# Expert layer in fp32 products on four 32-column tiles, 96 slots, rows turned on VectorE

### What is the reference?

```python
def swiglu(x, wi, wo):
    a, b = jnp.split(x @ wi, 2, axis=-1)
    return (jax.nn.silu(a) * b) @ wo

def moe_swiglu(x, router_w, wi, wo):          # x (264, 1024), wi (8, 1024, 7168), wo (8, 3584, 1024)
    top_v, top_i = lax.top_k((x @ router_w).astype(jnp.float32), TOP_K)
    gates = jax.nn.softmax(top_v, axis=-1)
    dispatch = jnp.sum(jax.nn.one_hot(top_i, N_EXPERTS, dtype=jnp.float32) * gates[..., None], axis=-2)
    y = jnp.zeros_like(x)
    for e in range(N_EXPERTS):
        y = y + dispatch[..., e:e + 1].astype(x.dtype) * swiglu(x, wi[e], wo[e])
    return y
```

### Which lines change?

A step now has 96 slots, as three groups of 32. Weights and slots go to TensorE as they are, in fp32, with no split. Each matmul has 32 slots stationary and 448 (up) or 512 (down) weight columns moving, and writes 32 partitions of a PSUM bank; four of them in a row write the four quarters of the partitions. The host lays the weights out in 32 up chunks of 128x1792 and 14 down chunks of 128x2048, and the ring takes all 28672 columns of the weight area (16 up chunks or 14 down chunks). VectorE transposes hidden rows and the next expert's rows in blocks of 32x32, so that no transpose is left on TensorE in a step, and the halves of the hidden dimension are worked off in two blocks. At the end of a step VectorE joins the partial sums of two PSUM banks into the slots' output rows. The rows of the next expert are loaded by four DMAs in place of one. The constants, the ring, the loop bodies of every engine, cut to the core:

```diff
-C = P
+SG, SL = 3, 32
+C = SG * SL
 ROUNDS = -(-T // C)
 PW = 15
 PCOL = PW + SEQ + (PW + 1) * NS
@@ -57,14 +57,18 @@
 DSET = 2
 ARENA = DRAW * DCH + DSET * 2 * DCH
 WREG = 28672
-PERX = 42
-NUP, NDOWN = 28, 14
-XCH = 2048
-XRAW = 7
-XSET = 3
-assert PERX % XRAW == 0 and PERX % XSET == 0
-
-TURNED = {4 * f + 10: f for f in range(FE // 512 - 1)} | {32: FE // 512 - 1}
+FQ = FE // 8
+UCH = 4 * FQ
+XCH = 2 * D
+NUP, NDOWN = 4 * KD, KE // 2
+PERX = NUP + NDOWN
+RUP, RDOWN = WREG // UCH, WREG // XCH
+RSTART = WREG // 2
+assert RUP * UCH == WREG and RDOWN * XCH == WREG and NUP % RUP == 0 and NDOWN == RDOWN
+assert RSTART % UCH == 0 and RSTART % XCH == 0
+UP_SEM = [0, 1, 2, 3, 4, 5, 6, 14, 7, 8, 9, 10, 11, 12, 13, 15]
+LOADS = [3] * RDOWN + [2] * (RUP - RDOWN)
+EARLIER = [2, 2, 2, 2, 3, 3, 2] + [0] * 9
...
+        def up_of(c):
+            return cut(ring, (RSTART + c % RUP * UCH) % WREG, UCH)
+
+        def down_of(j):
+            return cut(ring, (RSTART + j * XCH) % WREG, XCH)
...
             def step(e, after, st):
-
-                for c in range(XSET, PERX):
-                    load(e, c, lambda: sp.wait_ge(s("w_lo"), st * PERX + (c - XRAW + 1)))
-                for c in range(XSET if after is not None else 0):
-                    load(after, c, lambda: sp.wait_ge(s("w_lo"), st * PERX + (PERX + c - XRAW + 1)))
+                for c in range(RUP, NUP):
+                    sp.wait_ge(s("w_used"), st * PERX + (c - RUP + 1))
+                    load_up(e, c)
+                for j in range(NDOWN):
+                    sp.wait_ge(s("w_used"), st * PERX + (NUP - RUP + ((j + 1) * XCH - 1) // UCH + 1))
+                    load_down(e, j)
+                for c in range(RUP if after is not None else 0):
+                    sp.wait_ge(s("w_used"), st * PERX + under(c))
+                    load_up(after, c)
...
             with pool.Fori(0, last_step) as st:
-                pool.wait_ge(s("gat_mm"), st + 2)
-                pool.dma_start(xrow, step_rows[bass.ds(st + 1, 1)].rearrange("a p n -> p (a n)")).then_inc(s("xrow_loaded"), 16)
+                pool.wait_ge(s("xs_ready"), st + 1)
+                following = step_rows[bass.ds(st + 1, 1)].rearrange("a (s p) n -> p (a s) n", s=SG)
+                for q in range(4):
+                    pool.dma_start(xrow[SL * q:SL * (q + 1)].rearrange("p (s c) -> p s c", s=SG), following[:, :, 2 * P * q:2 * P * (q + 1)])\
+                        .then_inc(s("xrow_loaded"), 16)
                 pool.wait_ge(s("y_out"), st + 2)
-                pool.dma_start(step_rows[bass.ds(st, 1)].rearrange("a p n -> p (a n)"), yslot).then_inc(s("y_stored"), 16)
+                pool.dma_start(step_rows[bass.ds(st, 1)].rearrange("a p n -> p (a n)"), yslot[0:C]).then_inc(s("y_stored"), 16)
                 pool.wait_ge(s("y_stored"), st * 16 + 32)
             pool.wait_ge(s("pos_mm"), 2)
...
             def expert(st, last):
-                for c in range(XSET, PERX):
-                    halve(c, st)
-                    if c % 4 == 0 and c // 4 - 1 < FCN:
-                        f = c // 4 - 1
-                        a.wait_ge(s("up_mm"), st * NUP + (4 * f + 2))
-                        if f >= 2:
-                            a.wait_ge(s("up_h"), st * FCN + (f - 1))
-                        a.activation(esil[f % 2], bank(2 * (f % 2))[:, :], ACT.Silu).then_inc(s("up_sil"), 1)
-                    if c in TURNED:
-                        f = TURNED[c]
-                        a.wait_ge(s("ht_mm"), st * FCN + (f + 1))
-                        a.activation(hTh[:, 4 * f * C:4 * (f + 1) * C], bank(4 + f % 2), ACT.Copy).then_inc(s("ht_hi"), 1)
-                    if c == NUP + 3 and last:
-                        a.wait_ge(s("pos_mm"), 2)
-                        a.activation(spread[:, :], PP[1][:, 0:384], ACT.Copy).then_inc(s("xt_hi"), 1)
-                    elif c == NUP + 3:
-                        a.wait_ge(s("gat_mm"), st + 3)
-                        slots()
+                for b in range(2):
+                    if b:
+                        a.wait_ge(s("up_h"), st * (2 * SG) + SG)
+                    a.wait_ge(s("w_used"), st * PERX + (16 * b + KD))
+                    for g in range(SG):
+                        a.activation(esil[g], bank(g)[:, 0:FQ], ACT.Silu).then_inc(s("up_sil"), 1)
...
+            def rows_out(st, last):
+                z1, z2 = bank(6), bank(7)
+                for h in range(2):
+                    v.tensor_copy(yslot[2 * SL:C, 512 * h:512 * (h + 1)], z2[64 * h:64 * h + SL, :]).then_inc(s("y_part"), 1)
+                for h in range(2):
+                    v.tensor_copy(yslot[0:2 * SL, 512 * h:512 * (h + 1)], z1[64 * h:64 * (h + 1), :])
+                    v.wait_ge(s("y_part"), st * 2 + (h + 1))
+                    half = yslot[2 * SL:C, 512 * h:512 * (h + 1)]
+                    ins_ = v.tensor_tensor(half, half, z2[64 * h + SL:64 * (h + 1), :], ALU.add)
+                    if last:
+                        ins_.then_inc(s("y_part"), 1)
+                    elif h:
+                        ins_.then_inc(s("y_out"), 1)
...
             def expert(st, last):
-                for c in range(XSET, PERX):
-                    halve(c, st * PERX + (c + 1))
-                    if c == 4 and last:
+                for b in range(2):
+                    n0 = SG * b
+                    v.wait_ge(s("w_used"), st * PERX + (16 * b + 16))
+                    if b:
+                        v.wait_ge(s("h_turned"), st * 2 + 1)
+                    for g in range(SG):
+                        v.wait_ge(s("up_sil"), st * (2 * SG) + (n0 + g + 1))
+                        v.tensor_tensor(hslot[g], esil[g], bank(SG + g)[:, 0:FQ], ALU.mult).then_inc(s("up_h"), 1)
+                    for g in range(SG):
+                        v.wait_ge(s("up_h"), st * (2 * SG) + (n0 + g + 1))
+                        at_ = g * KE * SL + b * FQ
+                        ins_ = v.transpose(hT[:, at_:at_ + FQ], hslot[g])
+                    ins_.then_inc(s("h_turned"), 1)
+                    if last and not b:
                         last_rows()
-                    if c % 4 == 2 and 0 <= c // 4 - 1 < FCN:
-                        f = c // 4 - 1
-                        v.wait_ge(s("up_sil"), st * FCN + (f + 1))
-                        v.wait_ge(s("up_mm"), st * NUP + (4 * f + 4))
-                        if f >= 2:
-                            v.wait_ge(s("ht_mm"), st * FCN + (f - 1))
-                        v.tensor_tensor(hslot[f % 2], esil[f % 2], bank(2 * (f % 2) + 1)[:, :], ALU.mult)\
-                            .then_inc(s("up_h"), 1)
-                    if c in TURNED:
-                        f = TURNED[c]
-                        v.wait_ge(s("ht_hi"), st * FCN + (f + 1))
-                        sl = slice(4 * f * C, 4 * (f + 1) * C)
-                        v.tensor_tensor(hTl[:, sl], bank(4 + f % 2), hTh[:, sl].bitcast(F32), ALU.subtract)\
-                            .then_inc(s("ht_lo"), 1)
-                    if c == NUP + 3 and not last:
-                        slots(st + 3)
-                    if last and c in (34, 37, 40):
-                        collect((c - 34) // 3, 0)
                 if last:
-                    for t in range(3):
-                        collect(t, 1)
+                    for j in range(2):
+                        for t in range(3):
+                            collect(t, j)
+                else:
+                    v.wait_ge(s("xrow_loaded"), st * 64 + 64)
+                    for g in range(SG):
+                        ins_ = v.transpose(xs[:, g * 2 * P:(g + 1) * 2 * P], xrow[:, g * 2 * P:(g + 1) * 2 * P])
+                    ins_.then_inc(s("xs_ready"), 1)
...
             def expert(st, last):
                 def up(c):
-                    f, g = c // 4, c // 2 % 2
-                    pe.wait_ge(s("w_lo"), st * PERX + (c + 1))
-                    w = [as_chunk(x[c % XSET][:, :], c) for x in (whi, wlo)]
-                    for k in range(4):
-                        kk = (c % 2) * 4 + k
-                        mm = split_product(bank(2 * (f % 2) + g), [x[:, kk * C:(kk + 1) * C] for x in (xsh, xsl)],
-                                           [x[:, k, :] for x in w], kk == 0, kk == KD - 1)
-                    mm.then_inc(s("up_mm"), 1)
-
-                def turn(f):
-
-                    pe.wait_ge(s("up_h"), st * FCN + (f + 1))
-                    if f >= 2:
-                        pe.wait_ge(s("ht_lo"), st * FCN + (f - 1))
-                    for x in range(4):
-                        mm = pe.transpose(bank(4 + f % 2)[:, x * C:(x + 1) * C], hslot[f % 2][:, x * P:(x + 1) * P], ident)
-                    mm.then_inc(s("ht_mm"), 1)
-
-                pe.wait_ge(s("xs_hi"), st + 2)
-                pe.wait_ge(s("xs_lo"), st + 1)
+                    b, k = c // 16, c % KD
+                    landed(st, UP_SEM[c % RUP], c // RUP)
+                    w = up_of(c)
+                    for g in range(SG):
```

(160 more changed lines are left out.)

149 lines of the change are left out of this document (55 added, 94 removed).

### What did one profiled run look like?

The page is one execution under the profiler, slowest core; times in us unless marked ns, Lnnn a source line. Parts: engine busy times, 40 slices in busy tenths (PEclk is TensorE's granted clock), DMA queues, the critical chain, the costliest instruction groups (busy, mean ns, idle before and its releaser), DMA issues.

```text
span 1657.9 us, 25160 instructions
## 1 busy us (share of the span) xinstructions
PE 1625.9 (98%) x9862; PEld 1409.6 (85%) x9862; DVE 1312.9 (79%) x1237; ACT 1055.3 (64%) x1009; POOL 59.8 (4%) x80
## 2 busy tenths in 40 slices
PE   8999999899999999999999999999999999999997
PEld 8989989899999998888788788788788788788885
DVE  7667788666665776788888888888888888888988
ACT  6466534454434535677876876877877777777775
POOL 0000040000000000200000000000000000000020
PEclk9999999999999999899999999999999999999999
DMA  6754286355545757799999999999999999999993
GB/s 262 279 214 172 81 297 225 123 191 183 187 159 175 291 212 287 304 396 354 390 365 355 392 359 360 382 370 361 389 362 356 393 363 353 396 355 366 368 371 153
DMA packets 74107, 495.25 MB, mean 299 GB/s; under 512 B 8456, under 2 KB 8712, under 8 KB 20656
## 3 DMA queue, kind: packets, MB, share of 16 engines
q1 hardware_dynamic: 65392, 460.71, 72.8%
q0 software_dynamic: 8640, 33.49, 5.5%
HBM read 465.92 MB, written 28.25 MB: 298 GB/s over the span
## 4 chain that ended last, share of the span: by engine, by line
PE 88%; DVE 5%; ACT 4%; issue 1%; DMA 1%; ACTq 0%; SPq 0%; DVEq 0%
PE PP L1779 77%; PE PP L2344 1%; ACT whi L902 1%; PE PP L2084 1%; PE PP L2094 1%; DVE dlo L375 1%; ACT dhi L369 1%; DMA ring<-in_mkv 1%; DVE wlo L1573 1%; PE PP L2319 1%; PE PP L1891 0%; ACT L902 0%; PE PP L1875 0%; PE PP L2224 0%; PE PP L1867 0%
## 5 line engine op out<-in xcount | busy, mean ns | idle before, releaser
L1573 DVE TENSOR_TENSOR wlo<-raw,whi 128x2048 fp32r<-128x2048 f32 x336 | 767.9, 2290 | 131.5 <-ACT whi L902 131.1
L902 ACT ACTIVATE whi<-raw 128x2048 fp32r<-128x2048 f32 x336 | 643.9, 1919 | 229.2 <-PE PP L1779 227.3
L1779 PE MATMUL PP<-whi,xsh 128*128 128x512 f32 x896 | 358.9, 401 | 1.9 <-DVE wlo L1573 1.0
L1779 PE MATMUL PP<-whi,xsl 128*128 128x512 f32 x896 | 354.7, 396 | 0.0
L1779 PE MATMUL PP<-wlo,xsh 128*128 128x512 f32 x896 | 354.6, 396 | 0.0
L375 DVE TENSOR_TENSOR dlo<-ring,dhi 128x2048 fp32r<-128x2048 f32 (+2 forms) x85 | 175.5, 2064 | 98.9 <-ACT dhi L369 98.7
L1779 PE MATMUL PP<-uh,dhi 128*128 128x264 f32 x736 | 214.7, 292 | 1.8 <-DVE dlo L375 1.1
L369 ACT ACTIVATE dhi<-ring 128x2048 fp32r<-128x2048 f32 (+2 forms) x85 | 147.1, 1730 | 107.1 <-PE PP L1779 83.5
L1779 PE MATMUL PP<-ul,dhi 128*128 128x264 f32 x736 | 210.5, 286 | 0.0
L1779 PE MATMUL PP<-uh,dlo 128*128 128x264 f32 x736 | 210.2, 286 | 0.0
L1779 PEld LDWEIGHTS PP<-whi,xsh 128*128 128x128 f32 x896 | 169.2, 189 | 44.4 <-DVE wlo L1573 5.2
(11 more groups left out here) (475 smaller groups left out, 1938.1 us busy)
## 6 DMA issues: line engine op xcount, KB each, us to landing
raw<-in_w_e SPq DMA_DIRECT2D x336, 1024.0 KB, 4.9
ring<-in_wi SPq DMA_DIRECT2D x22, 1024.0 KB, 4.8
ring<-in_a_in SPq DMA_DIRECT2D x18, 1024.0 KB, 4.8
slot_rows<-ring POOLq DMA_DIRECT2D x25, 512.0 KB, 16.1
ring<-in_wo SPq DMA_DIRECT2D x16, 704.0 KB, 4.0
ring<-in_mkv SPq DMA_DIRECT2D x8, 1024.0 KB, 4.8
ring<-in_a_out SPq DMA_DIRECT2D x8, 768.0 KB, 4.1
ring<-in_b_in SPq DMA_DIRECT2D x6, 1024.0 KB, 5.2
```

What stands on the lines that cost most here:

```text
L902: a.activation(whi[c % XSET][:, :], raw_of(c), ACT.Copy).then_inc(s("w_hi"), 1)
L1573: v.tensor_tensor(wlo[c % XSET][:, :], raw_of(c), whi[c % XSET][:, :].bitcast(F32), ALU.subtract)\
L1779: mm = pe.matmul(out, lhs[l], rhs[r], start=first and i == 0, stop=last and i == 2)
```

### How long did it take before?

| | us |
|---|---|
| median of three runs | 1651.32 |
| the profiled execution's own time | 1659.33 |
| span of its instructions | 1657.9 |
| TensorE matmul busy | 1625.9 (98%) |
| TensorE weight load busy | 1409.6 (85%) |
| VectorE busy | 1312.9 (79%) |
| ScalarE busy | 1055.3 (64%) |
| TensorE's share of the chain that ended last | 88% |

### What was expected?

The prediction took TensorE to bound the expert steps, with DMA just under it. From 1651 us it took 96 for eight steps and added 3 for start and end: 1558 us, range 1528 to 1610.

### Did it help?

Change in run time: -4.3%.

The changed kernel takes 1583.18 us (1581.81 to 1584.11, four runs), against 1651.39 us for the kernel before in the same runs: a ratio of 0.957, with a 95% interval of 0.955 to 0.960. It is 68 us faster.

A forecast was written before the change was run, and what follows sets the result against it.

The forecast's parts named there:

- The sum: Whole kernel: 1651 us before, minus 96 for eight steps, plus 3 for start and end, gives 1558 us.
- "at most" 2.12 columns per ns: Expert steps before the change: 258,048 column passes in a step of 121.5 us, 2.12 per ns at most.
- VectorE and ScalarE are off the path, and taking their work away buys nothing directly: Expert steps: both have slack (94.5 and 83 of 110 us), so removing all splitting from them buys nothing directly.
- The array work stays the same, and fp32 on four tiles passes at 2.39 columns per ns: Expert steps: 258,048 column passes before and after; four-quarter fp32 matmuls already in the kernel pass 2.39 per ns.
- A step takes 109.5 us: Expert steps: 108 us at that rate, 109.5 with chunk-border loss; a gain of 12 us a step, 96 in all.
- DMA stays just under TensorE, but could cost a few us a step: Expert steps: 44 MB weights and 0.8 MB rows take 106 us at 423 GB/s; a lower rate costs a few us.
- The end grows by about 5 us, the start saves 2: Kernel's ends: start loses some splitting, about 2 us saved; end gains joining of partial sums, about 5 us.
- An expert with 97 to 128 tokens could bring a second round of eight steps: Expert steps: strongest way to slower, some 870 us more, 2430 us; no own chance given, slower overall 0.06.

### Why was the prediction right, and the term that it missed?

The prediction was 1558 us, within 1528 to 1610; the kernel took 1583.18. The direction and the mechanism of the gain held. Of 93 us of forecast gain 68 came. The sum lacked a term of 30.7 us, standstill and low clock at the steps' borders, and its other terms erred by 5.5 us the other way. That the time still fell inside the range is partly luck: the upper side of the range had been left open for DMA, which cost nothing.

**The main cause of the gain.** A step has the same array work before and after, counted in column passes (moving columns times passes through the array, with tiles side by side counted once): 504 split matmuls of 512 columns are 258,048, and so are 96 groups of four tiles with 448 columns and 42 groups with 512, at four passes each. The gain is the rate at which they pass, and the transposes that left TensorE. Before, the split matmuls start 0.2325 us apart (2.20 columns per ns), 117.2 us a step, and the 36 transposes with what is lost around them add 4.6 us: 121.8. (The prediction had "at most" 2.12 columns per ns before, as it spread the transposes' time over the matmuls; it is the least that the rate can be, and the matmuls' own is 2.20.) After, an up chunk takes 2.255 us and a down chunk 2.575 us (5376 and 6144 passes, 2.38 and 2.39 per ns): 108.2 us in an undisturbed step. That is 13.6 us a step, 109 us for eight, of which 9.0 us a step are rate and 4.6 us transposes. Freed of the term below, the kernel took 1552.5 us, 98.9 less than before.

- *VectorE and ScalarE are off the path, and taking their work away buys nothing directly.* Right. With nearly all of the split left out of the kernel before, VectorE fell from 94.5 to 17.5 of 110 us, and the kernel took 1651.6 us, 0.999 of its time.
- *The array work stays the same, and fp32 on four tiles passes at 2.39 columns per ns.* Right; it was read off small fp32 matmuls of the dense part that already wrote four quarters in turn, and it carried over from 128 columns to 448 and 512. With fp32 products alone, in 128 slots and full width and with nearly no split, a step took 148.15 us and the kernel 1869.34: more passes (344,064) at the same rate. The rate needs four tiles abreast: with three matmuls in a row on one tile an up chunk took 3.13 us in place of 2.255, and the kernel 1813.78. The Trainium skill, FP8 and Floating Point Precision, section TensorE Precision Notes, has true fp32 as four passes through the array. This case's rows agree: 5376 passes counted that way took 2.255 us.
- *A step takes 109.5 us.* This is the step that failed. The undisturbed step is 108.2 us, better than that, but steps start 112.8 us apart, as the sum put the jump back at a step's end at nothing. At each of the six backward branches of TensorE's loop the engine stood still for 2.1 to 3.7 us (18.2 us in all), and behind five of them its granted clock was 0.50, 1.2 GHz, for a stretch. With TensorE's steps written out the gaps were gone and the kernel took 1552.5 us, 30.7 less: 18.2 of standing still, 10.6 in up projections slowed by the clock, and some 2 us that are not placed.
- *Why there.* The loop body had become too long to stay on the core. Counted in records, the profile's entries for single instructions of TensorE, 552 fp32 matmuls are two matmul and two weight-load records each, 2208, where the kernel before had 540 with one of each, 1080. In 550 us of steps 49 instruction packets were loaded, and none in the kernel before. With the same loop and an inner loop over the two halves of the up projection (1440 records) no packet came, no gap was left, and the kernel took 1551.65 us, though it branches back more often. And the kernel before, with two steps in its body (2160 records), got instruction packets and two gaps at its two backward branches, 0.6 and 1.5 us. The Trainium skill, Runtime: NRT & Kernel Launch, section Instruction fetch mechanics, gives TensorE's instruction memory as 2048 instructions, refilled in blocks of 16 KiB of 256 instructions. The runs agree: bodies of 1080 and 1440 records stayed, bodies of 2160 and 2208 were loaded again, in the changed kernel 0.80 MB in 49 packets, 16 KB each. The same section says that a taken branch whose target isn't in the current window of two pages has to fetch it before execution goes on. A window of two such blocks, 512 instructions, does not fit this case: jumps back over 1080 records, and over the 768 of the inner loop, left no gap. By these runs the limit lies somewhere between 1440 and 2160 records.
- *DMA stays just under TensorE, but could cost a few us a step.* It cost nothing: with the gaps gone DMA brought 412 to 414 GB/s, TensorE waited for no weights in the steps, and the issuer of the weight loads waited for TensorE and for nothing else. There was little room left: with the steps written out a load of up weights took 24 us to land in place of 9.
- *The end grows by about 5 us, the start saves 2.* The end grew by 4.3 us (13.4 to 17.7). TensorE waits 3.8 us ahead of the last sums, where it waited 0.8, which is the joining; and the twelve matmuls behind that wait then start 0.43 us apart at a granted clock of 0.50, in place of 0.23 us, which is some 2 us more. So the size was right and the cause only in part. The 2 us at the start did not show: the first expert matmul comes at 662.9 us in the kernel before with nearly no split, and at 661.3 to 665.1 in the changed kernel and its variants. (In the profile of the kernel before it comes at 668.8, but that execution had a granted clock of 0.50 to 0.57 between 660 and 670 us.)
- *An expert with 97 to 128 tokens could bring a second round of eight steps.* Did not occur: there were eight steps.

What forecast against outcome leaves: 1583.2 less 30.7 is 1552.5, where the sum had 1558. Its 1.3 us a step too many is 10 us; 2.8 us of it go back to the first step, whose up projection runs partly at the low clock, and about 2 us to the start that didn't gain.

Two things are open. Why split fp32r matmuls start 0.2325 us apart and not 0.2133 (512 columns at 2.4 GHz) is not settled; it isn't the load that VectorE and ScalarE put on memory. And the single gaps differ, 2.1 to 3.7 us, for no reason that the profile shows.

### What carries over to other kernels?

Count column passes (columns by passes by groups of tiles) and take the rate from a matmul of the same kind that the trace already has; that gave a step to 1.3 us here. Count the records of a loop body too: an fp32 matmul is four of them. Bodies of 2160 and 2208 records paid at every backward branch, bodies of 1080 and 1440 did not. It shows as idle time with "issue" as its releaser and as packets on the instruction queue in the middle of the loop. An inner loop over equal halves took it away: here it turned a gain of 4.3% into one of 6.1%.

### What did the runs show of the hardware?

- A backward branch of TensorE to code that has to be loaded again left it idle for 2.1 to 3.7 us behind matmul records 0.107 us apart (36.05 us for 336), and for 0.6 and 1.5 us behind matmuls 0.2325 us apart. Code that was loaded in order left no gap (44 packets in 550 us).
- Behind idle stretches of 2.47 to 3.67 us TensorE's granted clock fell from 1.00 to 0.50; behind one of 2.13 us it stayed at 1.00. 18.2 us of gaps cost 30.7.
- fp32 matmuls on different 32-column tiles can start out of program order. With three in a row on one tile, down matmuls began at 767.26 us, up matmuls before them in the program at 767.60. That order cost a factor of 1.39 (3.13 for 2.255 us a chunk).
- DMA into one core held 412 and 414 GB/s over 550 us in the two runs without gaps (226.8 and 227.9 MB, nearly all of it weights), with TensorE reading fp32 on four tiles all the while.
